# Two modulation blocks moved from TensorE to VectorE in a layer step on eight cores

## The edit

The ada blocks 10 and 13 (counted in blocks of 512 columns; four units each) leave TensorE. VectorE multiplies each slab by the two conditioning values of its row and adds it to two sums of 128 x 512 in fp32, two slabs in each of two halves of a unit. After a block's last unit, TensorE adds the two sums over the partitions into the group's accumulator, by two matmuls with a column of ones. The units of such a block alternate with those of the narrow block that follows (q block 1, gate block gb 1) in place of running ahead of it. SyncE waits for VectorE before it refills the buffer of such a unit. The sums lie in the room of the gate `ga`.

```diff
 U_LATE, Y_LATE = 20, 2
-NARROW = "aqaaqagaagaaaaagaggagaagg"
+NARROW = "aqawqagawgaaaaagaggagaagg"
 WIDE_GAPS = (5, 4, 4, 6, 6, 8, 8, 8, 4, 7, 4, 4, 7, 5, 4, 4)
...
     query = [block("q", m, D) for m in range(AW // BLOCK)]
+    on_vector = []
     for z in NARROW:
-        rest += {"a": ada, "g": gate, "q": query}[z].pop(0)
-    assert not ada and not gate and not query
+        if z == "w":
+            on_vector = ada.pop(0)
+            VECTOR_BLOCKS.append(on_vector[0][1])
+            continue
+        for x in {"a": ada, "g": gate, "q": query}[z].pop(0):
+            rest += on_vector[:1] + [x]
+            on_vector = on_vector[1:]
+    assert not ada and not gate and not query and not on_vector
     for x in inputs:
...
 GROUP_OF = {m: g for g, blocks in enumerate(ADA_GROUPS) for m in blocks}
+
+
+VECTOR_UNITS = [n for n, (k, m, u, c) in enumerate(UNITS) if k == "ada" and m in VECTOR_BLOCKS]
+VECTOR_AT = {}
+for _n in VECTOR_UNITS:
+    for _half in range(2):
+        VECTOR_AT.setdefault(_n - 2 + _half, []).append((_n, _half))
+FOLD_AFTER = {n + 2: UNITS[n][1] for n in VECTOR_UNITS if UNITS[n][2] == UNITS[n][3] - 1}
 C_AT_COL = 2 * (KU - 1)
...
 
-    def settle(self):
-        self.eng.wait_ge(self.sem, self.count)
+    def settle(self, still_running=0):
+        self.eng.wait_ge(self.sem, self.count - still_running)
 
...
     c_sil = c_pad[:, :, C_AT_COL:C_AT_COL + 2]
+    one_pad = put("one_pad", [P, 4 * KU - 1])
     rows = [put(f"rows{i}", [P, BLOCK]) for i in range(2)]
...
     r_gates = room(2 * KD * NT * 4)
-    gates = {g: put(g, [P, KD, NT], r_gates + i * KD * NT * 4) for i, g in enumerate(("ga", "gb"))}
+    gates = {g: put(g, [P, KD, NT], r_gates + i * KD * NT * 4) for i, g in enumerate(("gb", "ga"))}
     attT, yT = (put(n, [P, KA, NT]) for n in ("attT", "yT"))
+    vector_sum = put("vector_sum", [P, 2, BLOCK], r_gates + KD * NT * 4)
 
...
                     sp.wait_ge(S["unit_done"], n - RING + 1)
+                if n - RING in VECTOR_UNITS:
+                    sp.wait_ge(S["vector_done"], VECTOR_UNITS.index(n - RING) + 1)
                 name, block = ("win", IN_BLOCK[kind] + m) if kind in IN_BLOCK else (kind, m)
...
                 kind, m, u, count = UNITS[n]
+                if n in VECTOR_UNITS:
+                    pe.wait_ge(S["unit_done"], n)
+                    pe.sem_inc(S["unit_done"], 1)
+                    return
                 w = ring[n % RING]
...
                 last.then_inc(S["unit_done"], 1)
+
+            def fold(m):
+
+                of = accumulator("ada", m)
+                blocks = ADA_GROUPS[of[1]]
+                width, nth = 2 * len(blocks), VECTOR_BLOCKS.index(m)
+                pe.wait_ge(S["vector_summed"], nth + 1)
+                for j in range(2):
+                    at = 2 * KU - 1 - 2 * blocks.index(m) - j
+                    last = t.matmul(bank[BANK_OF[of]][j * QUAD:j * QUAD + width, :], one_pad[:, at:at + width], vector_sum[:, j, :], start=False, stop=False)
+                last.then_inc(S["folded"], 1)
 
...
                     swap_tables()
+                if n in FOLD_AFTER:
+                    fold(FOLD_AFTER[n])
                 for i in TURN_AFTER.get(n, ()):
...
             own.mark(v.memset(c_pad[:], 0.0))
+            own.mark(v.memset(one_pad[:], 0.0))
+            own.settle()
+            own.mark(v.memset(one_pad[:, 2 * KU - 1:2 * KU], 1.0))
             for b in bank[:5]:
...
                 w = NO if kind == "down" else NT
+                if (kind, m) == ("ga", 0):
+                    dve.wait_ge(S["folded"], len(VECTOR_BLOCKS))
                 out = dict(q=qT, ssm=mT, glu=glu, ga=gates["ga"], gb=gates["gb"]).get(kind, xr)[:, tiles(m), 0:w]
...
 
+            def vector_half(n, half):
+
+                _, m, u, count = UNITS[n]
+                nth, w = VECTOR_BLOCKS.index(m), ring[n % RING]
+                if half == 0:
+                    dve.wait_ge(landed[n % RING], 16 * (n // RING) + 16)
+                    if u == 0 and nth:
+                        dve.wait_ge(S["folded"], nth)
+                own.settle()
+                for k in (2 * half, 2 * half + 1):
+                    kk = u * KU + k
+                    for j in range(2):
+                        cols, to = w[:, k * BLOCK:(k + 1) * BLOCK], vector_sum[:, j, :]
+                        if kk == 0:
+                            own.mark(v.tensor_scalar(to, cols, c_sil[:, kk, j:j + 1], None, MUL))
+                        else:
+                            if k % 2:
+                                own.settle(1)
+                            own.mark(v.scalar_tensor_tensor(out=to, in0=cols, scalar=c_sil[:, kk, j:j + 1], in1=to, op0=MUL, op1=ADD))
+                if half:
+                    own.settle()
+                    dve.sem_inc(S["vector_done"], 1)
+                    if u == count - 1:
+                        dve.sem_inc(S["vector_summed"], 1)
+
             def read_wide(i):
...
                     side(STEP_AFTER[n])
+                for of_unit in VECTOR_AT.get(n, ()):
+                    vector_half(*of_unit)
             layer_norm(1, NO, param("ln2_g"), param("ln2_b"), y_out[:])
```

More of the change, by code:

```diff
@@ L50 @@
 LEAD = 4
-GATES_LATE = 4
+NARROW_LATE = 4
 TABLES_AFTER, SINES_AFTER = 5, 14
@@ L120, in stream_of_units @@
     wide = [x for kind in ("k", "v") for m in range(AW // BLOCK) for x in block(kind, m, D)]
-    rest, late = rest[:-GATES_LATE], rest[-GATES_LATE:]
+    rest, late = rest[:-NARROW_LATE], rest[-NARROW_LATE:]
     assert len(WIDE_GAPS) == len(wide) and sum(WIDE_GAPS) == len(rest)
@@ L136, in stream_of_units @@
     return units
+VECTOR_BLOCKS = []
 UNITS = stream_of_units()
@@ L168 @@
 LAST_OUT, LAST_DOWN = ACC_NO["out", KD // KU - 1], ACC_NO["down", KD // KU - 1]
+for _n, _m in FOLD_AFTER.items():
+    _b = accumulator("ada", _m)
+    assert min(n for n, x in enumerate(UNITS) if x[:2] == ("ada", _m)) > FIRST_OF[_b] and _n < END_OF[_b] and _m != ADA_GROUPS[GROUP_OF[_m]][-1]
+assert VECTOR_UNITS[0] > WIDE_ENDS[1] + 4 and max(FOLD_AFTER) < END_OF["ga", 0]
 TURN_AFTER = {}
@@ L383, in build @@
                  "ln_sum ln_mean ln_sd h2_ready ext_ready conv_done gelu_done f_ready out_stored y_stored kept half_landed y_final "
-                 "constants_made swap_done swapped rstd_ready turn_read glu_ready gate_in gate_ready glu_in state_in").split():
+                 "vector_done vector_summed folded constants_made swap_done swapped rstd_ready turn_read glu_ready gate_in gate_ready glu_in state_in").split():
         S[name] = nc.alloc_semaphore(name)
```

## The computation

```python
mod = jax.nn.silu(c) @ lp['w_ada'] + lp['b_ada']
sh1, sc1, g1, sh2, sc2, g2 = jnp.split(mod[:, None, :], N_MOD, axis=-1)

h = x * (1.0 + sc1) + sh1
cuts = [ATT_W, 2 * ATT_W, 3 * ATT_W, 3 * ATT_W + SSM_W, 3 * ATT_W + SSM_W + D_MODEL]
q, k, v, u, ga, gb = jnp.split(h @ lp['w_in'], cuts, axis=-1)
...
x = _layernorm(DN_ALPHA * x + (1.0 + g1) * (merged @ lp['w_out']), lp['ln1_g'], lp['ln1_b'])
h2 = x * (1.0 + sc2) + sh2
```

## Where the time went without the edit

| What | Value |
|---|---|
| Median of 3 runs | 1108.83 us (1107.31 to 1123.69) |
| The profiled execution, its own time | 1096.54 us |
| Its span, slowest core | 1095.0 us |
| TensorE matmul busy | 825.3 us (75%) |
| VectorE busy | 237.0 us (22%) |
| ScalarE busy | 107.7 us (10%) |
| GpSimd busy | 169.1 us (15%) |
| Moved by DMA | 358.96 MB, mean 328 GB/s |
| Chain that ended last | DMA 61%, PE 34%, DVE 2%, issue 2% |
| Median from issue to landing of an ada unit | 18.0 us |

### Its profile

One profiled execution on the slowest core, in us unless ns is written; L12 is line 12 of the kernel. 1 busy time (PEld: TensorE's weight loads), 2 busy tenths in 40 slices (PEclk: granted clock), 3 DMA queues, 4 the chain that ended last, 5 costly groups with the idle time before them and its releaser, 6 DMA issues.

```text
span 1095.0 us, 11939 instructions; the slowest of 8 cores (1086.3 to 1095.0 us)
## 1 busy us (share of the span) xinstructions
PE 825.3 (75%) x4066; PEld 277.6 (25%) x4066; DVE 237.0 (22%) x707; ACT 107.7 (10%) x222; POOL 169.1 (15%) x287
## 2 busy tenths in 40 slices
PE   2597889998988889698998765766666666666664
PEld 0032233333333323232352221212112212111111
DVE  1000000011324736310312123232222222200022
ACT  0111110011111011100321000100000000000000
POOL 3539851203520103000300000000000000000000
PEclk9999889999999999998989996999999999999998
DMA  9999999999999999999989999999999999999992
GB/s 286 339 339 332 339 345 298 327 342 341 333 336 329 334 343 334 332 340 340 315 303 321 342 345 329 340 345 342 330 341 341 340 337 338 338 341 344 337 337 97
DMA packets 52026, 358.96 MB, mean 328 GB/s; under 512 B 6424, under 2 KB 6952, under 8 KB 9856
## 3 DMA queue, kind: packets, MB, share of 16 engines
q1 hardware_dynamic: 48096, 344.94, 93.1%
q0 software_dynamic: 2864, 9.83, 2.9%
q10 hardware_dynamic: 1008, 3.44, 1.1%
HBM read 356.24 MB, written 0.90 MB: 326 GB/s over the span
## 4 chain that ended last, share of the span: by engine, by line
DMA 61%; PE 34%; DVE 2%; issue 2%; ACT 1%; SPq 0%; POOL 0%; DVEq 0%; POOLq 0%; ACTq 0%
DMA ring<-w_up 20%; DMA ring<-w_win 15%; DMA ring<-w_down 12%; PE bank L698 12%; PE bank L724 11%; DMA ring<-w_ada 9%; DMA ring<-w_out 4%; PE bank L719 3%; PE bank L703 2%; DMA ring<-w_att 1%; PE bank L736 1%; PE bank L815 1%; PE bank L798 0%; PE bank L811 0%; PE bank L773 0%
## 5 line engine op out<-in xcount | busy, mean ns | idle before, releaser
L724 PE MATMUL bank<-ring,h2T 128*48 128x512 f32 x704 | 170.0, 603 | 95.3 <-DMA ring<-w_up 85.0
L698 PE MATMUL bank<-ring,hT 128*128 128x512 f32 x384 | 182.0, 630 | 22.2 <-DMA ring<-w_win 18.4
L719 PE MATMUL bank<-ring,c_pad 128*8 128x512 f32 (+3 forms) x768 | 114.0, 660 | 51.0 <-DMA ring<-w_ada 50.8
L724 PE MATMUL bank<-ring,fT 128*40 128x512 f32 x352 | 85.6, 605 | 45.3 <-DMA ring<-w_down 45.2
L698 PEld LDWEIGHTS bank<-ring,hT 128*128 128x128 f32 x384 | 75.4, 201 | 128.4 <-issue 128.0
L724 PEld LDWEIGHTS bank<-ring,h2T 128*48 128x48 f32 x704 | 45.7, 123 | 205.1 <-issue 205.1
L925 ACT ACTIVATE rows<-bank 128x512 f32<-128x512 f32 x59 | 35.2, 597 | 630.2 <-PE bank L724 514.9
L724 PE MATMUL bank<-ring,h_own 128*48 128x512 f32 x320 | 74.3, 598 | 10.2 <-DMA ring<-w_win 10.1
L632 POOL COPY conv_out<-ext 128x8 f32<-128x8 f32 x22 | 4.2, 191 | 402.4 <-DVEq L1116 402.4
L724 PEld LDWEIGHTS bank<-ring,fT 128*40 128x40 f32 x352 | 21.9, 117 | 105.6 <-issue 105.6
L1111 DVE TENSOR_REDUCE ext<-bank 128x136 f32<-128x272 f32 x22 | 9.7, 442 | 178.6 <-PE bank L736 178.6
(11 more groups left out here) (313 smaller groups left out, 616.4 us busy)
## 6 DMA issues: line engine op xcount, KB each, us to landing
ring<-w_ada SPq DMA_DIRECT2D x96, 1024.0 KB, 18.0
ring<-w_up SPq DMA_DIRECT2D x88, 1024.0 KB, 19.9
ring<-w_win SPq DMA_DIRECT2D x64, 1024.0 KB, 18.3
ring<-w_down SPq DMA_DIRECT2D x43, 1024.0 KB, 19.6
ring<-w_out SPq DMA_DIRECT2D x16, 1024.0 KB, 19.5
ring<-w_ssm SPq DMA_DIRECT2D x8, 1024.0 KB, 16.4
ring<-w_att SPq DMA_DIRECT2D x8, 1024.0 KB, 13.3
ring<-w_glu SPq DMA_DIRECT2D x4, 1024.0 KB, 17.8
```

Of the source, the lines that this page charges most:

```text
L698: t.matmul(wide_bank(i, tt)[:], hT[:, kk, tt * P:(tt + 1) * P], cols, start=(kk == 0), stop=(kk == KD - 1))
L719: last = t.matmul(acc[k * QUAD:k * QUAD + width, :], c_pad[:, kk, at:at + width], cols, start=(u == 0 and m == blocks[0]), stop=(u == coun ...
L724: last = t.matmul(acc[rows_, :], a[:, kk, :], cols, start=(kk < 2), stop=(u == count - 1 and k >= KU - 2))
```

## Timing with the edit

The edit cost 2.2% of the run time.

The change made the kernel slower: 1131.27 us (median of five runs, 1129.94 to 1133.98) against 1108.83 us; the ratio is 1.0222, 95% interval 1.0200 to 1.0243. (The quotient of the two medians is 1.0202, since the median of the kernel before holds two disturbed runs that the ratio leaves out.) That the loss is over 2% is not certain, since the interval begins there. The profiled execution took 1133.98 us, its span is 1132.4 us on core 6, the slowest.

What follows compares the result with a forecast made beforehand. The prediction took weight transfers to bound the kernel where the change acts, with VectorE's delay hidden by queued transfers. The terms summed to between minus 2 and plus 2 us on the path, giving 1108 us, range 1098 to 1115 us.

Steps and rivals of the forecast that it cites:

- The transfers set the pace where the change acts: From 290 to 330 us, weight transfers set the pace: DMA engines busy 0.99 to 1.00 at 338 to 340 GB/s.
- relieving TensorE: Eight ada units off TensorE, four folding matmuls added: relieved of 3 us or more, without ending the transfers sooner.
- A pass at 0.71 us: Each of VectorE's 64 added passes over 128 x 512 takes about 0.71 us; a unit 5.7 us, a block 23 us.
- VectorE falls behind by 1 us in each pair, 3 to 4 us in all: In block 13, a vector unit and gate neighbour land in 6.2 us; VectorE needs about 7 us, delaying steps TensorE awaits.
- The queue hides it: At block 13, 16 us of queued weight transfers hide VectorE's delay of 3 to 4 us.
- The way to the other side: Passes slower or serialized with state-space steps; delay outgrows the queue, about 15 us come out, 1124 us; no separate chance given.

## Looking back

### Why the prediction was wrong

**The main cause.** VectorE's accumulating passes read two tensors in SBUF, the slab and the sum, and beside GpSimd's elementwise operations they took nearly three times as long. Alone, a pass took 0.68 us; beside GpSimd's three operations for the state-space branch (two products and their sum), four passes took 7.74 us. With these operations cut to an eighth the kernel took 1.0054 of the time before, and with GpSimd in full but passes of 0.68 us that read one operand it took 1.0069, against 1.0222 for the change. So the meetings, with all that followed from them, cost 1.5 to 1.7% of the time, 17 to 19 us. The remaining 0.5 to 0.7%, 6 to 8 us, stayed with passes at about their undisturbed length; with passes over 32 of the 512 columns 0.2% stayed (1.0019, 0.9996 to 1.0042). That points to the plain passes' time between the steps, but the intervals overlap.

That it is the second operand, and not the full-width result, is seen in the kernel before: VectorE's product of a tensor in PSUM and one in SBUF, with 432 columns written to SBUF, took 0.60 us beside GpSimd's operations as apart from them.

This agrees with what the Trainium skill states (SBUF — State Buffer, "Who interferes with whom"): a VectorE instruction with two SBUF inputs contends with a GpSimd instruction that reads SBUF, and one with a single input, outside the modes that use both of VectorE's port pairs, doesn't. The trace bears out both halves: 1.9 us a pass beside GpSimd with two inputs, 0.676 us with one.

**The transfers set the pace where the change acts: right.** Before, they ran at 336 GB/s with a share of 1.00 from 280 to 360 us on core 4. For the same reason relieving TensorE could gain nothing: block 10 alone on VectorE measured 0.9984 (0.9959 to 1.0009).

**A pass at 0.71 us: right alone, wrong in its place.** Undisturbed it took 0.68 us, but the mean from 280 to 360 us was 1.04 us on core 4. The estimate was scaled from a product that reads one of its two operands from PSUM; a pass with both tensors in SBUF is another case as soon as GpSimd is busy, and GpSimd's share of the stretch (6.6 and 5.8 busy us in two of its 10 us pieces before) was not in the sum beside VectorE's.

**VectorE falls behind by 1 us in each pair, 3 to 4 us in all: the step that failed.** Two rounds of state-space steps, each opened by VectorE's copy of tile U, took 33.0 us in the change on core 4 (32.9 to 33.0 on all eight); in the kernel before the same three copies stand at 279.61, 286.08 and 295.94 us, 16.3 us. The rounds thus fell behind by some 17 us, of which 9.7 went when GpSimd's operations were cut. With passes over 32 columns, in the same order of units, the two rounds took 17.3 us on the two cores with a granted clock of 0.98 (up to 20.2 us on the others, at 0.81 to 0.83), so all but about 1 us of the delay is the length of the passes. The sum set VectorE's busy time against the time in which the units land; what it left out is that passes in VectorE's program order stand ahead of the next step, and that GpSimd stretches them.

**The queue hides it: wrong at that size.** Sixteen us of queued transfers were held to hide any such delay. The 16.43 us from issue to landing, from which that was read, hold the unit's own transfer of some 3 us, so about 13 us stood ahead of it. TensorE was late already by the wide unit ahead of the rounds (sixteen of its matmul records took 9.91 us on core 6, where they had taken 7.1), and VectorE held refills back itself, for up to 10.4 us; SyncE issues transfers in order, so those behind had to wait too. The DMA engines, busy all the time before, were busy 0.74 of the time from 280 to 360 us on core 4, and the DMA rate fell from 336 to 248 GB/s, which is worth 21 us. Even without the meetings 0.5 to 0.7% remained, so the queue does not seem to have hidden the plain passes either.

**The way to the other side** that was named, passes that are slower or serialize with the steps, 1124 us, is what happened; it was given too small a chance and too small a size.

**Not settled: how much TensorE's clock adds.** The granted clock, averaged over cores and runs, was 0.88 in the change and 0.95 in the kernel before beside the experiments. A mean that low isn't needed for the loss: with block 13 alone it was 0.94, and the ratio was 1.0217 (1.0158 to 1.0277). But from 280 to 360 us the clock was low there as well, 0.79 to 0.85 on the eight cores (0.72 to 0.74 in the change), and a low clock goes with a lower DMA rate in that stretch even where block 13 stays on TensorE: with block 10 alone moved, two cores at 0.80 moved 303 and 305 GB/s and the six others, at 0.98 to 1.00, 336 to 339. By these rows that is about 8 of the 80 us (an estimate). Whether the clock fell there because TensorE waited for VectorE was not tested. The length of the rounds doesn't hang on it: two took 32.9 to 33.0 us on all eight cores, at 0.72 in the change as at 0.85 with block 13 alone.

### What to carry to other kernels

Before moving work to VectorE, look in the same stretch at what GpSimd does, and price a pass with two SBUF operands at the length of the GpSimd operation it will meet, not at its own. Work put between hand-offs in an engine's program order delays every engine that waits for the next hand-off, even where its busy share looks low over the whole span; and an engine that takes over the use of a ring's buffers also takes over the pace of the refills. A like block was free (ratio 0.9984) where the rounds of steps had not begun, though its first passes met GpSimd too (six took 9.50 us on one core); it cost 2.2% some 75 us later, where the steps stood behind it.

### What the runs showed of the hardware

The meeting lengthens both sides: passes from 0.68 to 1.9 us on average, GpSimd's operations from 1.93 to as much as 2.60 us. A sum over 512 columns, one operand in SBUF, took 676 ns beside the same operations. One operand alone does not spare an instruction, though: a copy of 1024 columns from SBUF to SBUF took 0.69 us apart from GpSimd's operations and 1.56 us where it met one (kernel before, core 4). The granted clock was 0.81 in each 20 us from 100 to 160 us on core 6 of the change, a value between its two levels of 1.2 and 2.4 GHz if read as a share of 2.4. The Trainium skill (TensorE: Matmul & The Clock Gate, Part 1) describes a peak-current limit at 13/16 of the clock, 0.81, and the rows agree with that figure; no run here shows what sets it off.
